# Selecting the last expert's rows from PSUM in fp32r high and low parts

### What does this kernel compute?

```python
def moe_swiglu(h, router, wg, wu, wd):
    probs = jax.nn.softmax((h @ router).astype(F32), axis=-1)
    vals, idx = lax.top_k(probs, TOP_K)
    vals = vals / jnp.sum(vals, axis=-1, keepdims=True)
    combine = jnp.sum(jax.nn.one_hot(idx, N_EXPERTS, dtype=F32) * vals[..., None], axis=-2)
    out = jnp.zeros(h.shape, F32)
    for e in range(N_EXPERTS):
        out = out + combine[..., e:e + 1] * swiglu(h, wg[e], wu[e], wd[e]).astype(F32)
    return out.astype(h.dtype)

def trunk(...):
    ...
        x = x + moe_swiglu(h, moe_router[j], moe_w_gate[j], moe_w_up[j], moe_w_down[j])
    return rmsnorm(x, final_norm_g), ...
```

### What does the change do?

- Expert visit i now finishes the rows of visit i-1 at its own head: ScalarE copies partitions 32-63 and 96-127, VectorE adds them to 0-31 and 64-95, and the sums are stored. The order of blocks in the down product is changed so that the two partial sums of a half of the width lie 32 partitions apart. `y_out` moves to the place of constants that are no longer used.
- The last selector is built during the first expert of a round: TensorE spreads the positions over the partitions (bank 6), and VectorE compares them with a constant `place`. It holds 0 or 1, in fp32r, and the token's weight is no longer in it.
- At the end ScalarE copies the last product from PSUM to `y_hi` in fp32r (all 128 partitions), VectorE writes the rest to `y_lo`, and TensorE multiplies the selector with both, with 64 rows of contraction per matmul; that also adds the two partial sums. `late` multiplies by the token weight.
- The three gathers' sums (`early`) stand ahead of this work, the Sqrt is called once ahead of it, and the outputs are stored from SyncE's queue.

```diff
@@ -118,6 +118,7 @@
         m = 1 << l
         lv[:, l] = (s // (2 * m) == t // (2 * m)) & (s % (2 * m) < m) & (t % (2 * m) >= m)
     put("lvl", lv)
+    put("place", 1 + np.arange(P) % 32)
     put("eps", np.broadcast_to(np.array([NEPS, GEPS]), (P, 2)).astype(f))
     return c
 
@@ -318,7 +319,7 @@
         last_slot = sb("expert_piece_slot", [P, PIECE])
         xe_mem = sb("expert_x_turned", [P, 2 * 8 * C])
         hide_mem = sb("expert_hidden_turned", [P, 2 * HB * C])
-        sb("mixers_rest", [P, 896])
+        sel_mem = sb("last_selection", [P, 896], F32R)
         earena = sb("expert_arena", [P, 9776])
         ps = ctx.enter_context(nc.psum_tensor("ps", [P, 8, 512], F32))
 
@@ -428,8 +429,8 @@
         gsel = part(earena, 6144, 3, C)
         act_g = part(earena, 6432, TG, GW)
         first_rows = part(earena, 6432, TG, 256)
-        y_half = part(earena, 4608, TG, 512)
-        y_out = part(earena, 3072, TG, 512)
+
+        y_out = part(cst, CONST["ones"][0], TG, 512)
         g_row = cst[:, CONST["lvl"][0] - 128:CONST["lvl"][1]]
         frees_at = 9264
         gfin = cst[:, CONST["dmask"][0]:CONST["dmask"][1]]
@@ -458,8 +459,11 @@
         pos_slot = part(earena, RB + 412, 3)
         last_visit = earena[:, RB + 416:RB + 417].bitcast(I32)
         marks = part(earena, RB + 418, 32)
-        last_sel = part(earena, 8480, 3, C)
-        last_turned = part(earena, 6432, TG, NT)
+
+        last_sel = part(sel_mem, 0, TG, NT)
+        pos_wide = part(earena, 7776, 3, P)
+        y_hi = part(ring_lo[MOE_SLOT[2]], 0, TG, 512)
+        y_lo = part(ring_lo[MOE_SLOT[2]], TG * 512, TG, 512)
         rounds_f = part(earena, RB + 28, 3)
         nri = earena[:, RB + 32:RB + 33].bitcast(I32)
         lg = part(earena, RB + 64, 3, 8)
@@ -732,7 +738,7 @@
             return 3 * ((e + group) % 2)
 
         X_AT = 9
-        last_sel_bank = (6, 7, 2)
+        POS_BANK = 6
         last_bank = (0, 6, 2)
 
         ret_in = ins["state_retention"][0].rearrange("b h (k p) e -> b h p k e", p=P)
@@ -822,8 +828,14 @@
             last = sp.value_load(last_visit[0:1, 0:1], min_val=NE - 1, max_val=ROUNDS * NE - 1)
             sp.wait_ge(w_used, last * EP + (2 * MRING + 3))
             sp.dma_start(marks[0:1, 0:16], ins["consts"][0:1, 0:16]).then_inc(w_seen, 16)
-            sp.wait_ge(y_store, last * 32 + 32)
+            sp.wait_ge(y_store, last * 32 + 64)
             sp.dma_start(marks[0:1, 16:32], ins["consts"][0:1, 0:16]).then_inc(w_seen, 16)
+            for t in range(3):
+                sp.wait_ge(fin_ok, t + 1)
+                if t < 2:
+                    sp.dma_start(outs["y_p"][0, P * t:P * t + P, :], yf[:, t, :]).then_inc(out_done, 16)
+                else:
+                    sp.dma_start(outs["y_s"].rearrange("b s d -> (b s) d"), yf[0:NS, 2, :]).then_inc(out_done, 16)
 
 
         @block.gpsimd
@@ -1178,25 +1190,30 @@
             i.then_inc(e_ok, 1)
             act.wait_ge(route_ok, 1)
             rounds = act.value_load(nri[0:1, 0:1], min_val=1, max_val=ROUNDS)
-            act.wait_ge(h_tok_ok, 2)
+            act.sem_inc(y_store, 32)
             with act.Fori(0, rounds) as r:
                 for e in range(NE):
                     i = r * NE + e
 
-                    act.wait_ge(y_ok, i * TG + 1)
+                    act.wait_ge(w_used, i * EP + 1)
+                    act.wait_ge(y_store, i * 32 + 32)
+                    b = moe_bank(e - 1, 4)
+                    for q in range(2):
+                        A.copy(y_out[64 * q:64 * q + 32], ps[64 * q + 32:64 * q + 64, b:b + TG, :]).then_inc(y_half_ok, 1)
+                    act.wait_ge(y_ok, i * 2 + 2)
                     rows = y_scr[bass.ds(i * C, C), :].rearrange("(t s) n -> s t n", t=TG)
                     for q in range(2):
-                        act.dma_start(rows[:, :, 512 * q:512 * q + 512], y_out[32 * q:32 * q + 32]).then_inc(y_store, 16)
+                        act.dma_start(rows[:, :, 512 * q:512 * q + 512], y_out[64 * q:64 * q + 32]).then_inc(y_store, 16)
                     for h in range(2):
                         act.wait_ge(w_used, i * EP + (2 * GROUP_PIECES * h + GROUP_PIECES + 1))
                         act.wait_ge(turn_ok, i * 2 + (h + 1))
                         b = moe_bank(e, 2 * h)
                         A.activation(act_g, ps[:, b:b + TG, 0:GW], ACT.Silu).then_inc(gate_ok, 1)
-                    act.wait_ge(x_scattered, 96)
-                    act.wait_ge(w_used, i * EP + (EP + 1))
-                    b = moe_bank(e, 4)
-                    for t in range(TG):
-                        A.copy(y_half[0:64, t, :], ps[64:P, b + t, :]).then_inc(y_half_ok, 1)
+
+            A.activation(red3[:, 0:1], eps_n, ACT.Sqrt)
+            act.wait_ge(w_used, rounds * (NE * EP) + 1)
+            for t in range(TG):
+                A.copy(y_hi[:, t, :], ps[:, moe_bank(NE - 1, 4) + t, :]).then_inc(last_hi_ok, 1)
 
             for t in range(3):
                 m = P if t < 2 else NS
@@ -1205,12 +1222,6 @@
                 act.wait_ge(fin_sq, t + 1)
                 A.activation(fsum[0:m, t:t + 1], fsum[0:m, t:t + 1], ACT.Sqrt, bias=eps_n[0:m], scale=1.0 / D)\
                     .then_inc(fin_std, 1)
-            for t in range(3):
-                act.wait_ge(fin_ok, t + 1)
-                if t < 2:
-                    act.dma_start(outs["y_p"][0, P * t:P * t + P, :], yf[:, t, :]).then_inc(out_done, 16)
-                else:
-                    act.dma_start(outs["y_s"].rearrange("b s d -> (b s) d"), yf[0:NS, 2, :]).then_inc(out_done, 16)
             act.wait_ge(out_done, 48)
             act.wait_ge(s_store, 16 * RH)
             act.wait_ge(hs_store, 16)
@@ -1709,7 +1720,7 @@
             V.tensor_scalar(rounds_f[:, 2:3], rounds_f[:, 0:1], float(2 * C), None, ALU.is_gt)
             link(V.reduce_sum(va, r1, AX.X))
             V.tensor_tensor(nri, rounds_f[:, 1:2], rounds_f[:, 2:3], ALU.add).then_inc(route_ok, 1)
-            for signal in (mult_ok, turn_ok, y_ok):
+            for signal in (mult_ok, turn_ok, last_sel_ok):
                 dve.sem_inc(signal, 1)
             V.tensor_scalar(vt, va, float(C), None, ALU.is_ge)
             link(V.tensor_tensor(rowf, rowf, va, ALU.add))
@@ -1749,17 +1760,18 @@
             V.tensor_tensor(w_early, wab, w_last, ALU.subtract)
             V.tensor_tensor(w_slot, w_last[:, 0, :], w_last[:, 1, :], ALU.add)
             link(V.tensor_tensor(pos_slot, at_last[:, 0, :], at_last[:, 1, :], ALU.add))
-            for t in range(3):
-                m = P if t < 2 else NS
-                i = V.tensor_scalar(last_sel[0:m, t, :], cc("slot")[0:m], pos_slot[0:m, t:t + 1], w_slot[0:m, t:t + 1],
-                                    ALU.is_equal, ALU.mult)
-            i.then_inc(last_sel_ok, 1)
+            V.tensor_copy(pos_wide, pos_slot.unsqueeze(2).to_broadcast([P, 3, P])).then_inc(last_pos_ok, 1)
             dve.wait_ge(route_ok, 1)
             rounds = dve.value_load(nri[0:1, 0:1], min_val=1, max_val=ROUNDS)
 
             with dve.Fori(0, rounds) as r:
                 for e in range(NE):
                     i = r * NE + e
+                    b = moe_bank(e - 1, 4)
+                    for q in range(2):
+                        z = slice(64 * q, 64 * q + 32)
+                        dve.wait_ge(y_half_ok, i * 2 + (q + 1))
+                        V.tensor_tensor(y_out[z], ps[z, b:b + TG, :], y_out[z], ALU.add).then_inc(y_ok, 1)
                     for h in range(2):
                         b = moe_bank(e, 2 * h + 1)
                         dve.wait_ge(gate_ok, i * 2 + (h + 1))
@@ -1770,11 +1782,12 @@
                                     act_g.rearrange("p t (f b) -> p t b f", b=HB)).then_inc(turn_ok, 1)
                     dve.wait_ge(x_row_in, i * 64 + 64)
                     turn_rows(x_row)
-                    dve.wait_ge(y_store, i * 32 + 32)
-                    b = moe_bank(e, 4)
-                    for t in range(TG):
-                        dve.wait_ge(y_half_ok, i * TG + (t + 1))
-                        V.tensor_tensor(y_out[0:64, t, :], ps[0:64, b + t, :], y_half[0:64, t, :], ALU.add).then_inc(y_ok, 1)
+                    if e == 0:
+
+                        dve.wait_ge(last_pos_full, r + 1)
+                        for t in range(TG):
+                            V.tensor_scalar(last_sel[:, t, :], ps[:, POS_BANK, 0:NT], 32.0 * t, cc("place"),
+                                            ALU.subtract, ALU.is_equal).then_inc(last_sel_ok, 1)
 
             def early(t):
 
@@ -1788,8 +1801,10 @@
 
                 m = P if t < 2 else NS
                 dve.wait_ge(last_full, t + 1)
-                V.tensor_tensor(yf[0:m, t, :].rearrange("p (a n) -> p a n", a=2), yf[0:m, t, :].rearrange("p (a n) -> p a n", a=2),
-                                ps[0:m, last_bank[t]:last_bank[t] + 2, :], ALU.add).then_inc(fin_in, 1)
+                V.scalar_tensor_tensor(out=yf[0:m, t, :].rearrange("p (a n) -> p a n", a=2),
```

(68 more changed lines are left out.)

### What did one profiled run look like?

One profiled execution on the slowest core, in us unless ns is written; L12 is line 12 of the kernel. 1 busy time (PEld: TensorE's weight loads), 2 busy tenths in 40 slices (PEclk: granted clock), 3 DMA queues, 4 the chain that ended last, 5 costly groups with the idle time before them and its releaser, 6 DMA issues.

```text
span 1687.6 us, 32152 instructions
## 1 busy us (share of the span) xinstructions
PE 1612.5 (96%) x14356; PEld 942.3 (56%) x14356; DVE 607.7 (36%) x941; ACT 405.2 (24%) x603; POOL 79.3 (5%) x106
## 2 busy tenths in 40 slices
PE   6999998999999988987999999999999999999997
PEld 6888876999999988873323323333233232332322
DVE  5666675567656877443010010100111001020014
ACT  4444543444445554531000000000000000000001
POOL 1122220000000011001000000000000000000010
PEclk9999998999999999987999999999999999999997
DMA  9578779546455444256999999999999999999991
GB/s 338 202 267 294 280 272 356 158 151 199 140 185 199 150 128 136 91 218 239 408 396 391 422 418 389 424 387 420 419 385 423 415 394 421 393 422 419 390 402 61
DMA packets 138232, 514.93 MB, mean 305 GB/s; under 512 B 6700, under 2 KB 61172, under 8 KB 129780
## 3 DMA queue, kind: packets, MB, share of 16 engines
q1 hardware_dynamic: 117476, 446.85, 68.6%
q0 software_dynamic: 15824, 57.97, 9.8%
q10 hardware_dynamic: 4800, 8.10, 1.4%
HBM read 472.43 MB, written 40.47 MB: 304 GB/s over the span
## 4 chain that ended last, share of the span: by engine, by line
PE 82%; DVE 8%; issue 3%; ACT 2%; DMA 1%; another core or an unknown queue 0%; POOL 0%; DVEq 0%; ACTq 0%; POOLq 0%
PE ps L1828 81%; DVE ring_low_parts L1285 1%; ACT ring_low_parts L946 1%; DVE ring L1332 1%; PE ps L1974 1%; DVE ring L1585 1%; DMA ring<-in_state_hgrn 1%; DMA ring<-in_state_retention 1%; DVE ring L1558 0%; DVE ring L1557 0%; DVE arena L1575 0%; DVE arena L1509 0%; DVE ring L1530 0%; ACT ring L1062 0%
## 5 line engine op out<-in xcount | busy, mean ns | idle before, releaser
L1828 PE MATMUL ps<-ring,expert_x_turned 128*32 128x448 f32 x5376 | 509.8, 541 | 5.0 <-DVE expert_x_turned L1734 5.0
L1828 PEld LDWEIGHTS ps<-ring,expert_x_turned 128*32 128x32 f32 x5376 | 163.8, 110 | 349.1 <-issue 348.9
L1828 PE MATMUL ps<-normed_high,ring_low_parts 128*128 128x264 f32 x1344 | 270.4, 292 | 14.4 <-ACT arena L1109 6.1
L1828 PE MATMUL ps<-ring,expert_hidden_turned 128*32 128x512 f32 x2496 | 270.0, 592 | 0.0
L1285 DVE TENSOR_TENSOR ring_low_parts<-ring,ring_low_parts 128x1024 fp32r<-128x1024 f32 (+2 forms) x180 | 208.0, 1163 | 103.2 <-ACT ring_low_parts L946 103.2
L946 ACT CAST ring_low_parts<-ring 128x1024 fp32r<-128x1024 f32 (+2 forms) x180 | 179.9, 1001 | 254.2 <-PE ps L1828 252.6
L1828 PEld LDWEIGHTS ps<-normed_high,ring_low_parts 128*128 128x128 f32 x1344 | 219.9, 193 | 16.9 <-ACT arena L1109 6.9
L1767 DVE TENSOR_TENSOR expert_arena<-expert_arena,ps 128x1344 f32<-128x1344 f32 x16 | 24.9, 1555 | 526.9 <-PE ps L1828 526.9
L1828 PEld LDWEIGHTS ps<-ring,expert_hidden_turned 128*32 128x32 f32 x2496 | 77.4, 110 | 190.1 <-issue 190.1
L1828 PE MATMUL ps<-normed_low,ring_low_parts 128*128 128x264 f32 x640 | 162.9, 289 | 0.0
L1828 PE MATMUL ps<-h_parts,ring_low_parts 128*128 128x264 f32 x1056 | 130.5, 286 | 1.7 <-DVE h_parts L1269 1.7
(11 more groups left out here) (271 smaller groups left out, 1229.6 us busy)
## 6 DMA issues: line engine op xcount, KB each, us to landing
ring<-in_moe_w_gate SPq DMA_DIRECT2D x64, 1792.0 KB, 18.4
ring<-in_moe_w_down SPq DMA_DIRECT2D x48, 2048.0 KB, 21.6
ring<-in_moe_w_up SPq DMA_DIRECT2D x48, 1792.0 KB, 18.4
expert_piece_slot<-in_moe_w_up SPq DMA_DIRECT2D x16, 1792.0 KB
ring<-in_ret_w_in SPq DMA_DIRECT2D x8, 2048.0 KB, 12.4
ring<-in_state_retention POOLq DMA_DIRECT2D x32, 512.0 KB, 8.1
out_ret_s<-ring POOLq DMA_DIRECT2D x32, 512.0 KB, 4.7
ring<-in_hg_w_in SPq DMA_DIRECT2D x8, 2048.0 KB, 8.5
```

The source lines that it names most:

```text
L1828: return nc.tensor.matmul(out, lhsT, rhs, start=first, stop=last)
```

### How long did it take before?

| | before |
|---|---|
| median of 3 runs | 1691.12 us (1687.99 to 1691.77) |
| profiled execution, its own time | 1689.45 us |
| its span, first to last instruction | 1687.6 us |
| TensorE busy | 1612.5 us, 96% |
| VectorE busy | 607.7 us, 36% |
| ScalarE busy | 405.2 us, 24% |
| mean granted TensorE clock | 0.971 of full speed |
| DMA moved | 514.93 MB, mean 305 GB/s |

### What was expected?

TensorE was taken to bound the expert loop, with the change acting behind the last down product. Saving 15 us on TensorE and perhaps 0.5 on the store, less 1 us, gave 14.5 us: 1676.5 us, range 1672 to 1682.

### Faster or slower?

Run time went down by 0.70%.

| | before | after |
|---|---|---|
| median | 1690.04 us (4 runs, 1687.99 to 1691.77) | 1678.04 us (4 runs, 1677.29 to 1679.24) |
| profiled execution, its own time | 1689.45 us | 1679.24 us |
| span | 1687.6 us | 1677.4 us |
| mean granted TensorE clock | 0.971 | 0.976 |

The kernel is faster by 12.0 us; the ratio is 0.9930, with a 95% interval of 0.9913 to 0.9947.

What follows compares the result with a forecast made beforehand.

Steps and rivals of the forecast that it cites:

- fp32r instructions of 0.23 us: Selecting product at the kernel's end: an fp32r instruction of 512 columns takes about 0.23 us at full clock.
- the kernel gets faster, through the end: Behind the last down product, 30.6 us before the change: the saving falls there; chance of faster 0.95.
- the sum of 14.5 us saved: Whole kernel: 15 us from TensorE, perhaps 0.5 from the store, less 1 us for spreading positions.
- TensorE's part: Selecting product behind the last down product: TensorE ends near 1665 instead of 1680.3, 15 us saved.
- The strongest way to a slower kernel: Reordered down product loses 8% of 270 us to poorer column-group overlap, 21 us, giving 1698 us; chance of slower 0.02.
- the early sums are done ahead: VectorE at the end: gathers land before the last product, no DMA traffic from 1654, so these sums finish beforehand.
- row halves at once: Selecting product's other two token tiles: 24 instructions need 5.6 us without overlap, less if the two row halves overlap.
- what stands behind TensorE: Tail after the selecting product: late sum, square, root and final scaling keep their 4.2 us; the store follows.
- The store: Kernel's last stage, 3.1 us before: shrinks by perhaps 0.5 us because the large ones leave earlier.
- One microsecond for spreading the positions: Expert loop on TensorE: three small products that spread the positions add about 1 us.

### Why the time fell by 12.0 us, and where the prediction was off

**The main cause.** The path behind the last expert's down product went from 30.6 to 17.0 us in the profiles. Half of the 13.6 us is TensorE's clock. In the kernel before, TensorE waited 4.7 us for the selector's copy, the granted clock went from 1.00 to 0.50, and the selecting product, 36 fp32 instructions, took 17.0 us. With nothing changed in the kernel before but products whose result is overwritten put into that wait, the clock stayed at 1.00, the product took 8.8 us, the end 6.9 us less, and the kernel 1682.15 us against 1691.43 beside it. The other 6.7 us, down to 17.0 from the 23.7 us of that run, are above all the emptied path ahead of the product: adding halves, sums of gathered rows and the selector's copy took 6.3 us between down product and selecting product (6.5 in that run), and one ScalarE copy of 0.6 us is left. About 1 us more lies behind the product (7.3 us after, 8.4 in that run); the product itself is no shorter, 9.0 us against 8.8. This split is worked out from the profiles; only the clock's part was measured by a run of its own.

The Trainium skill, in "TensorE: Matmul & The Clock Gate", What's actually happening, says that a hardware monitor sets the array's clock by how busy TensorE has been of late. The run with the filled wait agrees: 1.00 throughout, where 0.50 stood without it.

**The cheaper format was not the cause.** The prediction counted on fp32r instructions of 0.23 us. A value of the down product then goes as two fp32r parts, high and low, with one instruction for each, where one fp32 matmul is two instructions; so both forms of the selecting product have 36. With one fp32 product in place of the high and low parts, it took 8.1 us against 9.0, the end 15.3 us against 17.0, and the ratio to before was 0.9921 against 0.9930, inside each other's intervals. The fp32r instructions are the shorter ones: with the sums of gathered rows left out, the 36 took 5.2 us and the end 13.9 us, 1.4 less than with the fp32 product. In the changed kernel the wait for the low part, 1.5 us, and the lower clock behind it use that up.

**Right: the kernel gets faster, through the end.** The predicted 1676.5 us stands against 1678.04, and the sum of 14.5 us saved against 12.0. TensorE's part was put at 15 us less by an end 8 us behind the last down product; it ended 9.6 us behind it (1660.4 to 1670.0) instead of 23.3, so 13.7 us less. That this came so near is in part luck, for two misses offset each other: with the sums of gathered rows left out TensorE ended 5.8 us behind the last down product, 2.2 us earlier than the 8, since the instructions overlapped, and the held-up low part cost 3.8 us.

**Right: the down product's new order costs nothing.** The strongest way to a slower kernel was a down product that loses 8% of its 270 us, 21 us, to poorer overlap. Its 2496 instructions took 270.0 us before and 269.9 after, and one expert follows another every 108.2 us in both kernels where no weight is late.

**Wrong: "the early sums are done ahead".** VectorE adds the gathered rows of the other experts to the tokens (the early sums) before it writes the low parts. From DMA traffic that had ceased by 1654 before, the prediction took it that VectorE would be free when the last down product ended. It left out the length of the sums, six of 1.3 us, 7.8 in all: from 1654 on they could not have ended by the 1657.0 us of the last down product. In the changed kernel the first gathered rows were there at 1654.7, the last at 1658.0, and four of the six sums ran from 1658.0 to 1663.2, past the down product's end at 1660.4. (In the run with the fp32 product, where no sum waited for a second gather, the six ran without a gap from 1654.6 to 1662.4, still 2.4 us past it.) The low parts then started 2.9 us behind it, TensorE waited 1.5 us, and the clock fell to 0.50 for some 3 us in the middle of the product. With the sums left out the low parts started at 0.6 us, the clock stayed at 1.00, the product took 5.2 us instead of 9.0, and the end 3.1 us less. The median of that run was only 1.6 us below the changed kernel's, with loops that vary by more. Of the steps that missed, this one cost most.

**Left open: row halves at once.** The prediction summed 24 fp32r instructions at 0.23 us without overlap, and less if two products on different rows of the array overlap as the fp32 ones did. They do: with the sums of gathered rows left out, 36 instructions took 5.2 us, 0.14 us each. In fp32, 36 instructions of 512 columns took 8.1 us at clock 1.00, 0.22 us each, while one instruction of the fp32 down product, four of which run at once, takes 0.43 us by an estimate from its row (270.0 us / 2496 x 4). The Trainium skill, in "TensorE: Matmul & The Clock Gate", Part 3: Packing small matmuls, says that matmuls whose operands sit on different groups of rows run at the same time; the 0.22 us agree.

**Mis-sized: what stands behind TensorE.** The 4.2 us kept for the late sum (the product added to the tokens), square, root and scaling became 5.1: TensorE had ended at 1670.02, but the last late sum started at 1670.91 only, because VectorE was scaling the first token tile. The store took 2.2 us instead of 3.1, a gain of 0.9 where 0.5 was put down; its first large transfer was issued at 1671.0, 4.2 us before the last scaling ended, where before it was issued 1.8 us ahead of that point (1682.8 to 1684.5).

**The loop.** One microsecond for spreading the positions was right: the first expert grew from 36.1 to 37.2 us between its two multiplications (in these two profiles it is offset by a loop that started 0.9 us earlier, 825.7 against 826.6). But in the profiled execution the loop ended 3.4 us later, since the last expert took 3.3 us longer, waiting for weights that the kernel before had in time. That is no fixed cost of the change: the kernel before with the filled wait, whose loop is the old one, lost 3.5 us at the same place, and the kernel before alone ranged from 1684.5 to 1695.0 us over 11 runs. Weights stream at 406 to 407 GB/s for 650 us on end with a DMA share of 1.01 in both kernels, and TensorE needs them as fast as they come: an expert's 44 MB in the 108.2 us of an expert is 407 GB/s. That small differences of the stream therefore show at the end of the loop is an inference that no run tests, and whether the changed loop is late more often was not settled.

### What carries over to other kernels?

Before making a serial product at a kernel's end cheaper, look at the granted clock in its own stretch: here a wait of 4.7 us ahead of it went with a product of 17.0 us instead of 8.8, and filling the wait gave more than a better format. A shorter instruction pays only if its operands come in time: a late low part of 1.5 us and the clock behind it cost this kernel what fp32r would have given. When work is moved "ahead" of a point, add its full length to the landing of its last input, not just the landing. Read a gain at the end from that end's own length in the trace where the loop in front varies by more than the gain.

### What did the runs show beyond that?

A wait need not be long to cost clock. In the changed kernel TensorE was idle for 0.7 and 1.5 us within 4 us, and the clock still fell to 0.50 at about 1665.5, 1.5 us behind the second wait, and was back at 1.00 by 1669. In the run with the positions spread four times, whose end is the same, it was idle for 0.7 and 1.4 us, the clock fell inside the second wait and stayed at 0.50 for some 6 us, and the product took 9.7 us instead of 9.0. With the idle 0.7 us alone (sums left out, or one fp32 product) it stayed at 1.00. The loop's weight stream differs from run to run by more than any of the smaller terms here: the last distance, 36.1 us without a late weight, came out between 36.1 and 41.1 us in six profiles.
